# Two norms from one set of sums, head norms on a quarter of the columns, and an earlier attention start in a two-network kernel

### What is the reference?

```python
def rmsnorm(x, g):
    y = x * lax.rsqrt(jnp.mean(x * x, axis=-1, keepdims=True) + EPS)
    return y * g
def hybrid_layer(h, ...):
    z = rmsnorm(h, g_mix) @ w_in             # q, k, v, u, gates
    attn = dilated_band_attention(rotary(q), rotary(k), v)   # 3 groups, joined by lse
    y = gelu(s5_ssm(u, ...))                 # diagonal complex state space
    h = h + (gate_attn * (attn @ w_attn_proj) + gate_ssm * glu(y)) @ w_out
    h = h + (silu(n2 @ w_ffn_gate) * (n2 @ w_ffn_up)) @ w_ffn_down
    return h + sigmoid(h @ w_ple_gate) * (p_l @ w_ple_proj)
x = rmsnorm(hybrid_layer(x, ...), g_final)   # final norm of network one
# network two, layer 0 (convolution) and layer 1 (grouped-query attention)
m = silu(c) @ w_mod[i] + b_mod[i]            # six pieces; also for c_ctx
hl = rms_norm(xl, norm1_g[i]) * (1 + m[1]) + m[0]       # first norm of network two
ol = conv_module(hl)                         # pw1, gate, 31 taps, layer norm, silu, pw2
q, k, v = hl @ w_qkv                         # layer 1
q, k = axial_rope(rms_norm(q, q_norm)), axial_rope(rms_norm(k, k_norm))
xl = xl + m[2] * (softmax_attend(q, k, v) @ w_o)
xl = xl + m[5] * (relu(norm2(xl) @ w_ff1[i]) ** 2 @ w_ff2[i])
```

### What does the change do?

Four things are edited. (1) The final norm of network one and the first norm of network two take their roots from one set of squares (the second from squares weighted with the squared final gain); the final norm itself is written behind pointwise block 0, and modulation pieces 4 to 7 are multiplied behind that block, with their loads ahead of the loads of blocks 4 and 5. (2) In qkv the sums of the head norms are put on 128 columns (four quarters on four groups of partitions), root and reciprocal act on 128 columns, and TensorE spreads them back; the cosine part of the rotation moves to GpSimd, the splits of four weight blocks to VectorE, and the last head units behind the first steps of the attention. (3) The attention of network one starts at block 17 (`ATT0`) rather than 20. (4) The output powers of the state space model get two buffers, those of groups 0 and 1 move from GpSimd to VectorE, and the copies `chunk_inputs` are dealt out over blocks 2 to 5.

```diff
 NBLOCKS = _b
 COUNT = dict(PHASES)
 U0, Q0, K0, V0, GATE0 = 0, 2, 8, 14, 20
+ATT0 = 17
 MODS = 48
 HALVES = 48
...
                 if name == "pw1":
                     for t in range(4):
                         load_mod(1, t)
-                    for l in range(6):
+                    for l in range(4):
+                        load(name, Pos(FIRST[name] + l, l))
+                    for t in range(4, 8):
+                        load_mod(1, t)
+                    for l in range(4, 6):
                         load(name, Pos(FIRST[name] + l, l))
                     sync.dma_start(vtaps, I["w_vtaps"]).then_inc(vtaps_landed, 16)
-                    for t in range(4, 12):
+                    for t in range(8, 12):
                         load_mod(1, t)
                     for c in range(4):
                         load_taps(c)
...
                 if 0 <= n - 2 < TR:
                     attention_pt(n - 2)
-            def chunk_inputs():
+            def chunk_inputs(j):
                 act.wait_ge(evac["in"], 2)
                 u4 = ssm_u.rearrange("p (c j) k -> p c j k", c=4)
-                for j in range(4):
-                    for s in range(4):
-                        act.activation(u4[32 * s:32 * s + 32, :, j, :],
-                                       u_s[32 * j:32 * j + 32, :, :].rearrange("p c (k s) -> p c k s", s=4)[:, :, :, s],
-                                       ACT.Copy).then_inc(u4_ready, 1)
+                for s in range(4):
+                    act.activation(u4[32 * s:32 * s + 32, :, j, :],
+                                   u_s[32 * j:32 * j + 32, :, :].rearrange("p c (k s) -> p c k s", s=4)[:, :, :, s],
+                                   ACT.Copy).then_inc(u4_ready, 1)
             def wv_copies(c):
...
                         act.wait_ge(y_done, NBATCH)
                     act.activation(gates[:, 2 * (l - GATE0):2 * (l - GATE0) + 2, :], bank, ACT.Tanh, scale=0.5)\
                        .then_inc(evac["in"], 1)
+                if l in (2, 3, 4, 5):
+                    chunk_inputs(l - 2)
                 if l in (5, 8, 11, 14):
                     wv_copies((l - 5) // 3)
                 if l in (12, 18):
...
                         act.activation(glus[:, 512 * s:512 * s + 512], pb[(4 if l == 1 else 0) + s][:, :],
                                        ACT.Sigmoid).then_inc(gsig_ready, 1)
-            for n in range(8, TR + 4):
-                attention_early(n)
-                after_glu(n - 8)
-                attention_late(n)
+            for l in range(4):
+                attention_early(28 - ATT0 + l)
+                after_glu(l)
+                attention_late(28 - ATT0 + l)
             def mix_hi(j):
...
                     for u in range(4):
                         act.activation(ring(SQ_AT[3], u), X[:, 1, 2 * u:2 * u + 2, :], ACT.Square)\
                            .then_inc(ctx_squares, 1)
-            act.wait_ge(ctx_summed, 4)
-            act.activation(rstd[:, 256:320], pb[1][:, 256:320], ACT.Sqrt, scale=1.0 / D, bias=epsb)\
-               .then_inc(ctx_std, 1)
+                if l == 3:
+                    act.wait_ge(ctx_summed, 4)
+                    act.activation(rstd[:, 256:320], pb[1][:, 256:320], ACT.Sqrt, scale=1.0 / D, bias=epsb)\
+                       .then_inc(ctx_std, 1)
+                    act.activation(stat[:, 50:51], epsb, ACT.Sigmoid)
             squares(act, 2, lambda u: [(evac["ple"], u + 1)])
-            std(act, 2)
+            act.wait_ge(fin_mean, 1)
+            act.activation(rstd[:, 64:128], rstd[:, 64:128], ACT.Sqrt).then_inc(std_ready, 1)
+            act.activation(rstd[:, 0:64], pb[0][:, 0:64], ACT.Sqrt, scale=1.0 / D, bias=epsb).then_inc(fin_std, 1)
             last_ahead("ple")
-            squares(act, 3, lambda u: [(n_ready, NBASE[2] + u + 1)])
-            std(act, 3)
             modulated(act, 3, 0, 0)
...
             def head_std(e):
                 n = UNITS[e]
                 act.wait_ge(gq_ms, e + 1)
-                act.activation(gsq[:, 512 * n:512 * n + 512], pb[MS_BANK[e]][:, :], ACT.Sqrt, scale=1.0 / 64,
+                act.activation(gsq[:, 512 * n:512 * n + 128], pb[UNIT_BANK[e]][:, 0:128], ACT.Sqrt, scale=1.0 / 64,
                                bias=epsb).then_inc(gq_std, 1)
             ph[0] = "qkv"
-            for l in range(7):
-                if l == 6:
-                    head_std(5)
-                    continue
+            for l in range(6):
                 p = Pos(FIRST["qkv"] + l, l)
-                ahead(p)
+                for e in units_of(l - 1):
+                    head_std(e)
+                if l < 5:
+                    ahead(p)
                 act.wait_ge(block_done, p.b + 1)
                 if l == 0:
                     for m in range(2):
                     c = act.activation(qg[:, 2 * (l - 2):2 * (l - 2) + 2, :],
                                        pb[2 + l][:, :].rearrange("p (a t) -> p a t", a=2), ACT.Copy)
                 c.then_inc(evac["qkv"], 1)
-                for e in units_of(l - 1):
-                    head_std(e)
                 for e in units_of(l):
                     head_squares(e, l)
+            head_std(5)
             def gexp(i):
                 for b in range(2):
...
                     gout((i - 5) // 2)
                 if 0 <= i - 2 < GSTEPS:
                     gpt(i - 2)
+            ahead(Pos(FIRST["qkv"] + 5, 5))
             ph[0] = "wo"
             each_block(act, "wo", but_last("wo"))
             squares(act, 6, lambda u: [(evac["wo"], u + 1)])
...
+                    if t == 3:
+                        craw = crw[:, :, 4 * c:4 * c + 4, :]
+                        dve.tensor_tensor(x1, craw, per_state(10, 2, c), ALU.mult)
+                        link(dve.tensor_tensor(x2, craw, per_state(20, 1, c), ALU.mult))
+                        dve.tensor_tensor(t_[:, 0, :, 3, :], x1[:, 0], x2[:, 1], ALU.add)
+                        link(dve.tensor_tensor(t_[:, 1, :, 3, :], x2[:, 0], x1[:, 1], ALU.add))
+                        continue
+                    dve.tensor_tensor(x1, t_[:, :, :, t - 1, :], per_state(16, 1, c), ALU.mult)
+                    link(dve.tensor_tensor(x2, t_[:, :, :, t - 1, :], per_state(14, 1, c), ALU.mult))
+                    dve.tensor_tensor(t_[:, 0, :, t, :], x1[:, 0], x2[:, 1], ALU.add)
+                    i = dve.tensor_tensor(t_[:, 1, :, t, :], x1[:, 1], x2[:, 0], ALU.subtract)
+                    if t < 7:
+                        link(i)
+                    else:
+                        i.then_inc(ca_ready, 1)
+                        dve.wait_ge(ca_ready, c + 1)
+            dve.wait_ge(z_ready, 1)
+            dve.wait_ge(ssm_landed, 32)
+            output_powers(0, 3, 8)
             def ssm_in(c):
                 v = pb[5][:, :].rearrange("p (s x) -> p s x", s=2)
...
+                attention(l - ATT0)
                 ahead(Pos(l, l))
+                if l in (3, 4):
+                    output_powers(1, *((3, 5), (5, 8))[l - 3])
                 if l in (6, 9, 12, 15):
                     ssm_in((l - 6) // 3)
                 if l in (7, 10, 13, 16):
...
                     link(dve.tensor_tensor(s, s, plep[:, 512 * u:512 * u + 512], ALU.mult))
                     xu = X[:, 0, 2 * u:2 * u + 2, :]
                     dve.tensor_tensor(xu, xu, s.rearrange("p (a t) -> p a t", a=2), ALU.add).then_inc(evac["ple"], 1)
+                    dve.wait_ge(evac["ple"], u + 1)
+                    for c in (2 * u, 2 * u + 1):
+                        i = dve.scalar_tensor_tensor(fin_q[:, c, :], X[:, 0, c, :], gfin2[:, c:c + 1], X[:, 0, c, :],
+                                                     ALU.mult, ALU.mult)
+                    i.then_inc(fin_sq, 1)
                 but_last("ple")(p)
-            dve.wait_ge(ctx_std, 1)
-            dve.reciprocal(rstd[:, 256:320], rstd[:, 256:320]).then_inc(ctx_rstd, 1)
-            norm_gain(2, C["gfinal"])
-            def modulate_amul(layer, s, g):
-                sc = mods[:, layer, 8 * s:8 * s + 8, :]
-                gb = g.unsqueeze(2).broadcast_to([P, 8, 2])
-                link(dve.scalar_tensor_tensor(amul[:, :, :], sc, 1.0, gb, ALU.add, ALU.mult))
+                if l == 3:
+                    dve.wait_ge(ctx_std, 1)
+                    dve.reciprocal(rstd[:, 256:320], rstd[:, 256:320]).then_inc(ctx_rstd, 1)
+            def final_roots():
+                dve.wait_ge(sq_used, SQBASE[3])
+                link(dve.tensor_scalar(rstd[:, 128:192], pb[0][:, 0:64], EPS / D, EPS * EPS, ALU.mult, ALU.add))
+                dve.wait_ge(fin_summed, 4)
+                dve.scalar_tensor_tensor(rstd[:, 64:128], pb[1][:, 0:64], 1.0 / D, rstd[:, 128:192], ALU.mult, ALU.add)\
+                   .then_inc(fin_mean, 1)
+                dve.wait_ge(std_ready, ROOT[3])
+                dve.reciprocal(rstd[:, 64:128], rstd[:, 64:128]).then_inc(rstd_ready, 1)
+                dve.wait_ge(fin_std, 1)
```

(215 more changed lines are left out.)

77 lines of the change are left out of this document (40 added, 37 removed).

### What does the profiler show before the change?

One profiled execution on the slowest core, in us unless ns is written; L12 is line 12 of the kernel. 1 busy time (PEld: TensorE's weight loads), 2 busy tenths in 40 slices (PEclk: granted clock), 3 DMA queues, 4 the chain that ended last, 5 costly groups with the idle time before them and its releaser, 6 DMA issues.

```text
span 1578.3 us, 24890 instructions
## 1 busy us (share of the span) xinstructions
PE 1466.6 (93%) x10748; PEld 1255.1 (80%) x10748; DVE 734.6 (47%) x871; ACT 613.7 (39%) x753; POOL 437.4 (28%) x360
## 2 busy tenths in 40 slices
PE   6979999988999997999799999999999859989999
PEld 5768899888999995765276888888886735889999
DVE  7544635555555355567554122122125387444443
ACT  5512454434334456221345222222225327454442
POOL 4997822100002410000000233442320330024543
PEclk9979999999999997999899999999999979999999
DMA  7644678354555566676435232322322320245552
GB/s 266 213 161 161 212 245 276 122 167 143 181 184 187 187 217 219 197 237 191 131 109 172 95 107 80 107 98 89 106 87 100 107 80 1 61 134 181 186 187 80
DMA packets 158259, 239.35 MB, mean 152 GB/s; under 512 B 5682, under 2 KB 128594, under 8 KB 158034
## 3 DMA queue, kind: packets, MB, share of 16 engines
q1 hardware_dynamic: 153360, 232.85, 44.7%
q10 hardware_dynamic: 4800, 5.08, 1.3%
HBM read 227.55 MB, written 1.05 MB: 145 GB/s over the span
## 4 chain that ended last, share of the span: by engine, by line
PE 78%; DVE 7%; POOL 6%; ACT 5%; issue 2%; DMA 1%; SPq 0%; DVEq 0%; POOLq 0%; ACTq 0%
PE bank L1849 23%; PE bank L1850 22%; PE bank L1851 22%; PE bank L2148 2%; PE bank L1917 2%; ACT A L572 1%; DVE A L1584 1%; ACT ahi L576 1%; PE bank L2296 1%; PE bank L2000 1%; DVE A L1586 1%; DVE wlo L1066 1%; PE bank L546 1%; DMA A<-in_w_mod 1%; DVE stat L1621 1%
## 5 line engine op out<-in xcount | busy, mean ns | idle before, releaser
L1849 PE MATMUL bank<-ahi,whi 128*128 128x256 f32 (+1 forms) x2480 | 794.8, 320 | 30.7 <-DVE alo L562 8.4
L1850 PE MATMUL bank<-alo,whi 128*128 128x256 f32 (+1 forms) x2480 | 785.2, 317 | 0.0
L1851 PE MATMUL bank<-ahi,wlo 128*128 128x256 f32 (+1 forms) x2480 | 784.6, 316 | 0.0
L1066 DVE TENSOR_TENSOR wlo<-raw,whi 128x2048 fp32r<-128x2048 f32 x154 | 354.3, 2301 | 549.9 <-ACT whi L616 549.7
L616 ACT ACTIVATE whi<-raw 128x2048 fp32r<-128x2048 f32 x160 | 306.2, 1914 | 751.2 <-PE bank L1851 751.2
L1849 PEld LDWEIGHTS bank<-ahi,whi 128*128 128x128 f32 x2480 | 479.9, 194 | 78.2 <-issue 28.4
L1850 PEld LDWEIGHTS bank<-alo,whi 128*128 128x128 f32 x2480 | 480.3, 194 | 28.0 <-issue 0.7
L1851 PEld LDWEIGHTS bank<-ahi,wlo 128*128 128x128 f32 x2480 | 479.5, 193 | 28.8
L1824 POOL TENSOR_TENSOR A<-A 128x512 f32 (+1 forms) x48 | 96.7, 2026 | 531.7 <-ACT A L937 531.7
L1806 POOL TENSOR_TENSOR alo<-A,ahi 128x512 fp32r<-128x512 f32 (+1 forms) x43 | 125.8, 2928 | 360.7 <-ACT ahi L816 360.7
L1471 DVE SCALAR_TENSOR_TENSOR A<-A,decay 128x512 f32<-128x512 f32 x80 | 53.7, 744 | 0.0
(11 more groups left out here) (264 smaller groups left out, 1220.3 us busy)
## 6 DMA issues: line engine op xcount, KB each, us to landing
raw<-in_w_ff SPq DMA_DIRECT2D x64, 1024.0 KB, 5.2
A<-in_w_mod SPq DMA_DIRECT2D x60, 512.0 KB, 4.7
raw<-in_w_in SPq DMA_DIRECT2D x28, 1024.0 KB, 8.3
modraw<-in_w_mod SPq DMA_DIRECT2D x36, 512.0 KB, 4.8
raw<-in_pw SPq DMA_DIRECT2D x12, 1024.0 KB, 6.5
raw<-in_w_ffn_gate SPq DMA_DIRECT2D x11, 1024.0 KB, 5.2
raw<-in_w_ffn_up SPq DMA_DIRECT2D x11, 1024.0 KB, 5.3
raw<-in_w_ffn_down SPq DMA_DIRECT2D x11, 1024.0 KB, 4.9
```

What stands on the lines that cost most here:

```text
L1066: dve.tensor_tensor(wlo[:, k % 2, :], raw[:, (k + 2) % 4, :], whi[:, k % 2, :].bitcast(F32), ALU.subtract).then_inc(wlo_ready, 1)
L1849: pe.matmul(out_, w_hi, a_hi, start=start, stop=False, **kw)
L1850: pe.matmul(out_, w_hi, a_lo, start=False, stop=False, **kw)
L1851: return pe.matmul(out_, w_lo, a_hi, start=False, stop=stop, **kw)
```

### What were the times without the change?

| quantity | value |
|---|---|
| median of 3 runs | 1579.45 us (1578.59 to 1580.0) |
| profiled execution, time | 1580.18 us |
| its span | 1578.3 us |
| TensorE busy | 1466.6 us (93%) |
| VectorE, ScalarE, GpSimd busy | 734.6, 613.7, 437.4 us |
| share of TensorE in the chain that ended last | 78% |
| TensorE busy in 60 to 120 us, granted clock | 51.91 us, 0.86 |
| TensorE busy in 600 to 640 us, granted clock | 31.71 us, 0.79 |
| TensorE busy in 1260 to 1300 us, granted clock | 23.30 us, 0.74 |
| TensorE busy in 230 to 300 us, granted clock | 70.00 us, 1.00 |

### What was predicted before the run?

TensorE was taken to bound the kernel, the change acting in three stretches where it idles. Terms of -16, -1.5 and -25 us summed to -42.5 us, so 1537 us, range 1523 to 1553 us.

### Did it help?

New time over old: 0.978, so faster.

The changed kernel takes 1544.49 us in the median of four executions (1543.43 to 1545.94), beside 1579.02 us for four executions of the kernel before: a ratio of 0.978, with a 95% interval of 0.976 to 0.980. The profiled execution has a span of 1542.5 us. TensorE is busy for 1457.6 us of it, 9.0 us less than before, so about 27 of the 35.8 us of span are idle time of TensorE that has gone, and the rest is matmuls that ran at the higher granted clock.

A forecast was written before the change was run, and what follows sets the result against it.

The forecast's parts named there:

- First stage: Before ffn: lighter GpSimd work, dealt-out copies and the earlier attention remove nearly all 17.8 us of TensorE waits; term -16 us.
- Four waits of TensorE: Before ffn: 6.5 us for the first forward turn, 4.4 input powers, 3.0 copies behind ScalarE's, 3.9 attention tail in glu.
- the 2 us: Before ffn: VectorE's extra output powers were to give back about 2 us of the waits removed.
- Shared sums: Final norm: one chain of sums starts pointwise block 0 about 11 us sooner, mostly lost to a transfer wait; term -1.5 us.
- The load in front: Behind pointwise block 0: pieces queue after pw1 load 5, which waits for VectorE's split behind the norm; next pieces about 633.
- Head norms: qkv: reciprocal on 128 columns under 1 us instead of 3.27, four query blocks run back to back; term -25 us.
- early turn of the attention: After the head norms: TensorE's turn, at 1306.53 us before, was to come near 1281.
- The other side: VectorE, with early output powers and four qkv splits beside GpSimd, falls behind and starves TensorE: 1584 us; chance of slower 0.03.

### Why the prediction held in the sum and missed in its terms

**The sum.** A gain of 42.5 us (1537 us) was forecast and 34.5 us measured, inside the range of 1523 to 1553 us. By the two traces it lies in three stretches: 18.0 us between the norm ahead of qkv and wo, 13.2 us in the first stage, 4.9 us between there and pw2 around the shared sums. The largest has a cause that a run isolated: with the six reciprocals put back from 128 to 512 columns the kernel took 1554.72 us, 10.2 us more than the changed kernel (7.8 us in the profiled execution), so about half of the 18.0. What the rest of the rework in qkv gained was not taken apart. With the output powers of groups 0 and 1 put back on GpSimd it took 1559.87 us, 15.4 us more, and the first stage was again as long as before (ffn at 374.27 us, before at 373.72). No run put the two separate norms back, so that the 4.9 us belong to the shared sums is read from traces alone.

**First stage, 16 us forecast, 13.2 measured.** Four waits of TensorE, 17.8 us together, were to go, and VectorE's extra output powers to give back about 2 us. The four waits went. The step that failed is the 2 us: the powers gave back one wait of 9.8 us. Their 20 operations ran from 44.97 to 56.95 us in one run, ahead of the split for which TensorE had been waiting since 49.97 us:

```profile
59.78 0.55 PE L1968 MATMUL bank<-ahi,whi 128*128 128x256 f32 x1 [9.81 <-DVE wlo L1085]
```

In the kernel before, VectorE was idle for 6.57 us at this place:

```profile
37.34 11.05 ACT L693 ACTIVATE A<-A 32x256 f32<-32x256 f32 x16
```

```profile
50.97 2.73 DVE L1066 TENSOR_TENSOR wlo<-raw,whi 128x2048 fp32r<-128x2048 f32 x1 [6.57 <-ACT whi L616]
```

That idle time existed only because ScalarE was late with its half of the split (`whi`), held up by the sixteen copies of the first line, which the same change dealt out. The powers were also stretched: one 128x128 operation of the run took between 0.28 and 1.13 us beside GpSimd.

A second size was missed: only waits were added up, and the waits had also left TensorE at the lower clock. The windows up to the first product of ffn, before and after (stretch, its length, busy us and instructions of PE, PEld, DVE, ACT and POOL, then the granted clock, DMA share and GB/s):

```profile
0.00:373.72 373.72, 331.72 (x3028) 300.33 (x3029) 201.84 (x309) 158.25 (x208) 184.25 (x258) 0.96 0.60 201
```

```profile
0.00:360.52 360.52, 323.54 (x3029) 293.46 (x3029) 224.69 (x349) 160.51 (x210) 164.66 (x220) 0.98 0.62 208
```

TensorE's idle time fell by 5.0 us and its busy time by 8.2 us for the same products; between 100 and 122 us its granted clock rose from 0.61 to 1.00. The two misses nearly cancelled, so that 13.2 lies near 16 is in part luck.

Nor was the 9.8 us a loss that could simply be won back. GpSimd had the first forward turn ready at 103.6 us, and TensorE came to it at 106.4, so less than 3 us were to be had before the next wait. With the powers dealt out behind the splits the wait of 9.8 us was gone, and the kernel took 1549.08 us, no less: TensorE waited in three small pieces instead (6.3 us together), with lower-clock matmuls behind them.

**Shared sums, 1.5 us forecast, 4.9 measured.** (The forecast's own times for the next pieces, 634.08 to about 633, make it 1.1.) That pointwise block 0 would start some 11 us sooner, and that most of it would be lost to a wait for modulation pieces behind it, came about: the block began at 596.70 us instead of 622.20, 13.2 us of that inherited, and the wait is 5.91 us, where 5.60 us had stood ahead of the block. The reason given was half of it. The load in front was said to hold the pieces; with the split it waits for moved ahead of the norm, the pieces were still issued at 611 us, because their ring of four frees a buffer only when piece 4 is multiplied. The wait fell to 2.47 us, and the time stayed at 1544.71 us.

By those pieces 3.3 us were gained, so the term was too small by 1.8 us. The other 1.6 us, net of 1.8 us of lower clock right behind the pieces, came at the convolution, where forty products behind a wait took 7.34 us before and 4.50 us after. The third line is from the kernel with only one split of the output projection moved, whose work here is the same:

```profile
754.62 7.34 PE L2148 MATMUL bank<-A 128*32 128x512 f32 x40 [4.16 <-issue]
```

```profile
739.34 4.50 PE L2273 MATMUL bank<-A 128*32 128x512 f32 x40 [3.49 <-issue]
```

```profile
738.25 6.20 PE L2274 MATMUL bank<-A 128*32 128x512 f32 x40 [3.59 <-issue]
```

The granted clock was 0.61, 1.00 and 0.72. At 6.20 us nothing of the 1.6 would be left: that part is the clock of one execution and not shown to be the change's.

**Head norms, 25 us forecast, 18.0 measured.** The reciprocal came out as forecast (0.94 us for 3.27), and so did the four query blocks back to back; the early turn of the attention came 20.3 us sooner in this stretch alone, not 25. What the sum left out is GpSimd's split for the output projection, which now runs into the first steps of the attention: two scales on VectorE took 6.17 us instead of 0.88, and TensorE waited 3.62 us for the turn behind them. The 2.3 us lost between that turn and wo are matmuls at the lower clock (granted 0.63 between 1259.6 and 1273.3 us). With only that split moved some 20 us earlier the kernel took 1538.89 us, 5.6 us less, and the granted clock there was 1.00. That is most of the missing 7 us, though by the trace about 1.5 us of it may be the clock's, which had fallen before the split began. The prediction knew that GpSimd stretches VectorE's operations, and used it only as the way to a slower kernel, not as a term.

The Trainium skill, "SBUF — State Buffer", section "SBUF: two separate sides", says that VectorE and GpSimd share one pair of ports under an exclusive lock, which a VectorE operation needs in a two-port mode or with two operands in SBUF, and that the loser waits for the whole instruction. The trace agrees: the second of the two scales ends 0.3 us after the 4.69 us split does. Beside a cosine part that GpSimd began at 1253.39 us, the sine part on VectorE, which reads PSUM, kept its 0.69 us, and the sum of two operands in SBUF behind it took 1.26 us instead of 0.69. By that rule a GpSimd operation placed beside such an operation on VectorE's path is a term of the sum, of up to its full length, here 4.69 us.

**The other side.** The way to a slower kernel, VectorE falling behind its splits, came true once, for 9.8 us, and not in qkv: with the four splits there on GpSimd again the kernel took 1544.72 us, no different.

### What carries over to other kernels?

Idle time of an engine in the old trace is room for new work only if its cause stays; look at what ends it, and whether the same change removes that. Before a wait is priced as a gain, ask what the next engine in line has ready by then: here GpSimd's forward turn was ready less than 3 us before TensorE came to it, so moving the work behind a wait of 9.8 us won nothing. Long GpSimd operations belong where VectorE has nothing on the path: the kernel with one split moved by 20 us was 5.6 us faster. A gain of 1 or 2 us in one stretch of one trace may be the clock's; look at the granted clock of that stretch in a second run first.

### What was not expected of the hardware?

Much the same wait lowers TensorE's clock in one execution and not in the next. Ahead of the forty products of the convolution TensorE waited 3.5 to 3.8 us in the changed kernel and in each of the six variants of it. In three of these seven executions (waits of 3.49, 3.62 and 3.66 us) the products took 4.50 us at a granted clock of 1.00, in four (waits of 3.59 to 3.78 us) 6.2 us at 0.72.

Several short waits can also cost TensorE more than one long one of greater sum. In the changed kernel one wait of 9.8 us came in a stretch at the lower clock that was nearly all idle (0.22 us busy of 10 between 50 and 60 us, granted clock 0.56); the step that holds it is 12.1 us longer than without it. With the powers dealt out, waits of 0.8, 3.0 and 2.5 us left TensorE busy at the lower clock (9.48 us busy of 12 between 100 and 112 us, granted clock 0.62), and their steps are 13.5 us longer, although TensorE had waited 3.5 us less.
